# Uneven slots for the visits of the side work in the first block of a streaming encoder layer

### What does this kernel compute?

```python
h = rmsnorm(x, norm1_g)
proj = h @ w_in                                   # q, k, v | 14 planes of RWKV features | 2 gate blocks
att = swa_prompt(q, k, v, attn_sinks)             # banded by chunks of 64, window 128, with sinks
rw, S_new, shift_new = rwkv7_mix(p_rw, ...)       # delta rule, a state carried from chunk to chunk
u = jnp.einsum('btnc,ncd->btnd', branches, w_branch)
merged = jnp.sum(jax.nn.sigmoid(gates) * u, axis=2)
x = x + merged @ w_out
h2 = rmsnorm(x, norm2_g)
x = x + (jax.nn.silu(h2 @ w_ffn_gate) * (h2 @ w_ffn_up)) @ w_ffn_down
```

### What was edited?

Only block 0's slots change. The end of each slot, as a share s of the pairs' time, becomes s + 0.25 s (1 - s) in place of s: a slot at the start is 1.25 times as long as before, one in the middle is as long, one at the end 0.75 times. The first start and the last end stay. Of block 0's time the four pairs' fronts (each with the tail of the pair before) and the last tail had 0.243, 0.226, 0.226, 0.226 and 0.080; they have 0.289, 0.242, 0.216, 0.191 and 0.062. No instruction is added or taken away.

```diff
         total = sum(w for w, _ in slots)
-        at, open_ = start, {}
+        at, open_, done = start, {}, 0.0
+
+        def when(share):
+            early = 0.25 * share * (1 - share) if b == 0 else 0.0
+            return start + (share + early) * (end - start)
+
         for w, both in slots:
+            done += w
+            z = when(done / total)
             if int(at) != int(at + 0.004):
                 at += 0.005
             for i, (p, v, tail) in enumerate(both):
@@ -424,8 +431,8 @@
                 if phase in open_:
                     p.when[open_[phase]] = (p.when[open_[phase]][0], at)
                 open_[phase] = v
-                p.when[v] = (at + 0.003 * i, at + w * (end - start) / total)
-            at += w * (end - start) / total
+                p.when[v] = (at + 0.003 * i, z)
+            at = z
```

### What did one profiled run look like?

How to read it: one execution, slowest core, us unless ns; L and a number is a source line. 1 busy time by engine, 2 the same in 40 slices (tenths; PEclk the granted TensorE clock), 3 DMA queues, 4 the chain that set the end, 5 groups by cost and what they waited for, 6 DMA issues and landing times.

```text
span 3139.1 us, 66044 instructions
## 1 busy us (share of the span) xinstructions
PE 3091.2 (98%) x27705; PEld 2628.9 (84%) x27705; DVE 1728.7 (55%) x2952; ACT 1065.8 (34%) x1957; POOL 310.9 (10%) x285
## 2 busy tenths in 40 slices
PE   8999999999999999999999999999999999999997
PEld 6777778888887888888888888998888889999997
DVE  6577554577767683355654265305666535554444
ACT  5545433344444443332232034303333312321111
POOL 0111200011111000011110000001111100022220
PEclk9999999999999999999999999999999999999999
DMA  4555543376666752554444672265444455466655
GB/s 162 165 195 169 159 155 98 104 248 207 217 209 217 268 193 94 172 171 143 151 144 151 194 256 95 88 216 185 131 129 136 138 157 179 148 222 196 195 188 190
DMA packets 272406, 536.49 MB, mean 171 GB/s; under 512 B 36208, under 2 KB 39664, under 8 KB 272112
## 3 DMA queue, kind: packets, MB, share of 16 engines
q1 hardware_dynamic: 272112, 532.27, 52.6%
HBM read 420.17 MB, written 112.08 MB: 170 GB/s over the span
## 4 chain that ended last, share of the span: by engine, by line
PE 92%; DVE 4%; ACT 1%; issue 1%; DMA 1%; SPq 0%; POOL 0%; DVEq 0%; ACTq 0%
PE PS L994 77%; PE PS L1056 6%; PE PS L1012 3%; PE PS L1115 1%; PE PS L1181 1%; PE PS L1165 1%; PE PS L1355 1%; PE PS L1105 1%; DVE wl L1901 0%; DMA wl<-weight_lo 0%; PE PS L1362 0%; PE PS L1151 0%; PE PS L1049 0%; ACT L1380 0%; PE PS L1141 0%
## 5 line engine op out<-in xcount | busy, mean ns | idle before, releaser
L994 PE MATMUL PS<-hh,wh 128*128 128x512 f32 x1864 | 749.5, 402 | 0.1
L994 PE MATMUL PS<-hh,wl 128*128 128x512 f32 x1864 | 728.0, 391 | 0.0
L994 PE MATMUL PS<-hl,wh 128*128 128x512 f32 x1864 | 727.3, 390 | 0.0
L1399 ACT ACTIVATE wh<-raw 128x512 fp32r<-128x512 f32 x452 | 283.3, 630 | 430.1 <-PE PS L994 347.4
L994 PEld LDWEIGHTS PS<-hh,wh 128*128 128x128 f32 x1864 | 350.0, 188 | 79.6 <-issue 2.1
L994 PEld LDWEIGHTS PS<-hh,wl 128*128 128x128 f32 x1864 | 350.1, 188 | 75.6
L1901 DVE TENSOR_TENSOR wl<-raw,wh 128x512 fp32r<-128x512 f32 x452 | 321.2, 714 | 162.6 <-ACT wh L1399 159.2
L994 PEld LDWEIGHTS PS<-hl,wh 128*128 128x128 f32 x1864 | 350.6, 188 | 68.0 <-issue 0.7
L994 PE MATMUL PS<-hh_last,wh 128*128 128x272 f32 x1024 | 212.8, 289 | 0.1
L994 PE MATMUL PS<-fh,wh 128*128 128x512 f32 x528 | 212.6, 403 | 0.0
L994 PE MATMUL PS<-hl_last,wh 128*128 128x272 f32 x1024 | 211.4, 288 | 0.0
(11 more groups left out here) (359 smaller groups left out, 5246.0 us busy)
## 6 DMA issues: line engine op xcount, KB each, us to landing
wh<-weight_hi SPq DMA_DIRECT2D x492, 256.0 KB, 2.8
wl<-weight_lo SPq DMA_DIRECT2D x492, 256.0 KB, 3.1
raw<-w SPq DMA_DIRECT2D x194, 512.0 KB, 3.8
weight_hi<-wh SPq DMA_DIRECT2D x164, 256.0 KB, 4.3
weight_lo<-wl SPq DMA_DIRECT2D x164, 256.0 KB, 4.6
raw<-w SPq DMA_DIRECT2D x92, 256.0 KB, 3.0
gate_scratch<-gst SPq DMA_DIRECT2D x48, 256.0 KB, 3.7
gb<-gate_scratch SPq DMA_DIRECT2D x48, 256.0 KB, 4.5
```

Of the source, the lines that this page charges most:

```text
L994: mm = pe.matmul(PS[:, bank(t) + f, 0:t.cols], wt[:, cols], mov[:, m, (t.half + f) * t.cols:(t.half + f + 1) * t.cols], start=(first and a ...
L1399: act.activation(wh[h % 4][:], src, ACT.Copy).then_inc(hi_done, 1)
```

### What were the times without the change?

| | |
|---|---|
| median of three runs | 3140.4 us (3139.95 to 3140.64) |
| profiled execution, its own time | 3140.88 us |
| its span | 3139.1 us |
| PE busy | 3091.2 us (98%) |
| DVE busy | 1728.7 us (55%) |
| ACT busy | 1065.8 us (34%) |
| POOL busy | 310.9 us (10%) |
| mean granted clock of TensorE | 0.998 |

### What was expected?

The prediction took TensorE to bound the kernel, nearly full where the change acts. Its terms, -2 - 0.9 - 1 + 0.7 + 0.7, summed to -2.5 us, giving 3137.9 us, range 3132.5 to 3143.0.

### Faster or slower?

The edit hardly moved the run time (+0.24%).

The changed kernel takes 3146.81 us (median of nine runs, 3145.29 to 3151.08) against 3140.08 us (3138.73 to 3140.85) for the kernel before, measured beside it: 6.7 us slower, a ratio of 1.0024 with a 95% interval of 1.0016 to 1.0032. The forecast was 2.5 us faster.

A forecast was written before the change was run, and what follows sets the result against it.

The forecast's parts named there:

- its price for pair 1: Pair 1's longer slots, 210 to 230 us: 2 us of 4.7 idle and half of the clock's 1.7 taken back.
- TensorE bounds the kernel: From 100 to 460 us TensorE is busy 346.30 of 360.00 us, so all stalls together are 13.7 us.
- Pair 1's mixed stretch: 210 to 230 us, the dearest place: TensorE idles 2.50 and 2.19 us; about 10% more quanta, -2 and -0.9 us.
- Pair 2's stretch: 2.05 us idle in 280 to 290 us; keeps its length, moves some 16 quanta later, 1 us taken back.
- Pair 3 and the last tail: Pair 3's mixed stretch 12% shorter, plus 0.7 us; last tail's final products about 2 quanta later, plus 0.7 us.
- The way to the other side: Last tail as serial chain, its 2 quanta a whole wait, pair 3's stalls growing: plus 5 against 2, 3143.4 us.
- slower by over 0.2%: Whole kernel's time, chance 0.06, beside within 0.2% at 0.81 and faster by over 0.2% at 0.13.

### Why was the prediction wrong?

The main cause of the 6.7 us: the new slots moved pair 1's LM, S1 and BO visits 14 to 15 quanta later, onto a fixed run of seven VectorE products (the block's first rows times their norm, 0.75 us each, at quanta 262 to 270) that belong to no pair and used to come behind BO. VectorE works through its instructions in the order in which they were merged by tag. The products therefore stood in front of the low part (`ccl`) that TensorE's BO sum, a product of pair 1, needs, and TensorE stood still for 3.98 us and then worked at the lower clock (granted 0.71 over 250 to 260 us, some 2.9 us more). With the products alone moved away, the changed kernel took 3140.97 us in place of 3146.81. With the slots even and the products alone moved onto LM, the kernel took 3145.42 us in place of 3140.19, with a wait of 4.05 us at the same instruction. The same move away was worth only 1.45 us to the even slots, so 4.4 us are the meeting, and not the products.

The step of the prediction that failed is its price for pair 1. It counted what pair 1's longer slots would give back and put at nothing what pair 1's visits would run into 12 to 15 quanta later, on VectorE's fixed work, though it said itself that the visits move against a fixed row. In place of that nothing the runs show 4.4 us (5.2 us with the even slots).

The other steps, each said in short and then judged:

- TensorE bounds the kernel, and all its stalls where the change acts are 13.7 us: right, and they became 18.7 us. The prediction took the 13.7 us as what was at stake. That bounds what a change of places can gain. It doesn't bound what it can lose.
- Pair 1's mixed stretch gets 10% more quanta, and gives back 2 us of its 4.7 us of idle time and half of the lost clock: half right. The 2.2 us wait for the tail's low part fell to 0.8 us. But a wait of 2.0 us for `rhs` appeared there, where there had been none, and the idle time of 210 to 240 us is 5.1 us (1.18 + 2.25 + 1.67), against 4.7 us in 210 to 240 us before (2.50 + 2.19 + 0.00). Longer slots moved the waits rather than took them away. The clock was full from 210 to 230 us in the changed kernel's trace, but the longer slots alone don't give that: in four traces with these longer slots it lost 1.7 us there in two and nothing in two, and in four with the even slots about 1.7 us each time.
- Pair 2's stretch moves behind the rounding of the fresh gate weights and the residual norm's low planes, 1 us back: right in size. Its idle time is some 2.2 us against 3.2. Here the prediction did ask how a moved pair would stand to fixed VectorE work, but only what pair 2 would leave behind, and not what pair 1 would arrive at. The products were in plain sight in the chain of waits of before, from 242.65 to 251 us, just behind pair 1's BO.
- Pair 3 and the last tail are squeezed, plus 0.7 us each: their stretches did get worse in the trace (pair 3 by 1.2 us, the end by 0.4), 1.6 us together against 1.4 forecast. The end's named wait, 0.4 us of the second branch for the tail's result, is gone; others came in its place (0.63 us at 433.9 us for ScalarE is the largest new one). With the new slots only from pair 1's S2 on, pairs 2 and 3 and the tail together, the kernel took 3139.56 us against 3140.19. By the trace it is pair 2's gain of 1.0 us that covers most of it.
- Nothing was forecast for pair 0, whose slots grew most. It lost 1.4 to 1.9 us by the medians: its waits at the softmax's transposed weights and the key products went from 1.2 us to 2.0 us and one of 0.54 us on a weight's low part came before them. With pair 0 alone put back to BO the kernel took 3145.43 us in place of 3146.81. The trace names the waits, but why they grow when the slots are longer wasn't tried. That a meeting with work outside the pairs does it here too is only argued.
- The way to the other side that was named, the squeezed last tail with 5 us, was the wrong one: it cost 0.4 us. The right one had no entry in the sum. The range ended at 3143.0 us, below even the 3143.4 us of the way it named, and "slower by over 0.2%", which came true with 0.24%, had a chance of 0.06.

The sum as measured, by medians: 4.4 us for the meeting, 1.4 to 1.9 us for pair 0, and a rest of 0.3 to 0.9 us that no run here assigns and that ten runs hardly tell from nothing.

### What carries over to other kernels?

When a schedule is made by merging several streams into one fixed order, moving one stream moves it against all that stays. List for each engine the work of the other streams that stands fixed in the range that the moved visits will reach, and price each serial hand-over there (who needs the result, and how much is put in front of it), before pricing the visits' own new lengths. Here the same seven short products cost 1.5 us where VectorE has slack, and 4 to 5 us more, by a 4 us wait and a clock drop, where TensorE waits for the instruction behind them.

### What did the runs show of the hardware that was not expected?

The lowered clock doesn't need one long gap. In the kernel before it was granted 0.83 over 220 to 230 us after gaps of 1.13, 1.38 and 2.19 us with work between them. In the changed kernel 1.18, 2.25 and 1.67 us of idle time in three neighbouring stretches of 10 us left it at 1.00.

Nor does the same idle time give the same clock each time. Four kernels with the longer slots of pair 1 all have one wait for `rhs` at about 217 to 221 us, of 2.05 to 2.07 us. In the changed kernel, and with pair 0 put back alone, the clock stayed at 1.00 behind it. In the two kernels that have the norm products early it fell, to 0.98 and 0.85 over 210 to 220 and 220 to 230 us in one and to 0.88 and 0.95 in the other:

```profile
220.00:230.00 10.00, 9.40 (x69) 7.11 (x69) 9.77 (x15) 3.62 (x7) 2.64 (x2) 0.85 0.31 110
```

At pair 0 it went the other way round. The changed kernel idled 2.5 us from 140 to 160 us and had 0.93 and then 0.90. With the norm products moved (they start at 173.8 us there, behind these stretches) it idled 2.4 us in the same places, and the clock was 1.00:

```profile
140.00:150.00 10.00, 9.47 (x42) 7.55 (x41) 6.32 (x9) 8.34 (x14) 3.82 (x3) 1.00 0.59 202
150.00:160.00 10.00, 8.11 (x72) 6.11 (x71) 8.23 (x12) 3.20 (x6) 1.61 (x1) 1.00 0.97 338
160.00:170.00 10.00, 10.00 (x68) 8.17 (x66) 8.31 (x18) 2.90 (x5) 1.42 (x2) 1.00 0.74 277
```

Each of these is one trace of one kernel, so whether the clock varies by itself or by some difference between the kernels is not shown. Either way, one profile's clock loss at a small stall can't be taken as the kernel's. The changed kernel's nine runs spread over 5.8 us, the kernel before's over 2.1, which fits such a variation but isn't traced to it. The Trainium skill, page "TensorE: Matmul & The Clock Gate", section "What's actually happening", says that the clock has two states, and that how many matmuls run in the slow one at a kernel's start is "run-variable". The traces agree on the states, 0.43 and 0.23 us between dense matmuls. The differences above lie in mid-kernel; what the kernel's start does was not looked at here.
